# A hybrid decoder block on eight cores: the SSM input u goes from its stage straight into blocked rows, and the states of own tokens are made in one step

**Profiler page.** The page is one execution under the profiler, slowest core; times in us unless marked ns, Lnnn a source line. Parts: engine busy times, 40 slices in busy tenths (PEclk is TensorE's granted clock), DMA queues, the critical chain, the costliest instruction groups (busy, mean ns, idle before and its releaser), DMA issues.

```text
span 803.7 us, 6930 instructions; the slowest of 8 cores (797.9 to 803.7 us)
## 1 busy us (share of the span) xinstructions
PE 588.8 (73%) x2836; PEld 214.8 (27%) x2836; DVE 182.4 (23%) x456; ACT 69.2 (9%) x133; POOL 114.8 (14%) x148
## 2 busy tenths in 40 slices
PE   5899738799849949699886666676656666666655
PEld 2453224244334414233231111111111111111111
DVE  2870006959429503710010000000000000000001
ACT  2310011111012104001010000000000000000000
POOL 4838632507104000000000000000000000000000
PEclk9999959989969978899989999999999999999999
DMA  9999963847957876999999999999999999999995
GB/s 258 336 331 319 328 226 106 254 150 239 298 173 251 287 239 185 342 337 347 335 329 346 345 347 329 340 345 347 335 336 345 346 343 323 345 346 347 328 340 199
DMA packets 47983, 241.10 MB, mean 300 GB/s; under 512 B 15052, under 2 KB 16110, under 8 KB 20302
## 3 DMA queue, kind: packets, MB, share of 16 engines
q1 hardware_dynamic: 34144, 233.32, 86.5%
q10 hardware_dynamic: 13248, 5.83, 2.7%
q0 software_dynamic: 560, 1.51, 0.6%
HBM read 237.77 MB, written 2.88 MB: 299 GB/s over the span
## 4 chain that ended last, share of the span: by engine, by line
DMA 53%; PE 5%; ACT 0%; DVE 0%; DVEq 0%; issue 0%
DMA w_raw<-wstream 53%; PE main L941 4%; PE side L963 0%; PE side L1075 0%; DVE out_by_gain L905 0%; ACT out_squares L554 0%; DVEq L232 0%; PE side L981 0%; ACT stats L550 0%; DVE stats L813 0%
## 5 line engine op out<-in xcount | busy, mean ns | idle before, releaser
L941 PE MATMUL main<-w_raw,h_own 128*64 128x512 f32 x832 | 208.3, 629 | 63.1 <-DMA w_raw<-wstream 63.0
L941 PE MATMUL main<-w_raw,relu_squared 128*64 128x512 f32 x512 | 125.2, 611 | 70.1 <-DMA w_raw<-wstream 70.1
L934 PE MATMUL main<-h,w_raw 128*128 128x512 f32 (+1 forms) x320 | 127.9, 556 | 11.9 <-DMA w_raw<-wstream 11.9
L941 PEld LDWEIGHTS main<-w_raw,h_own 128*64 128x64 f32 x832 | 55.3, 143 | 194.2 <-issue 112.8
L934 PEld LDWEIGHTS main<-h,w_raw 128*128 128x128 f32 x320 | 59.4, 194 | 78.7 <-issue 66.3
L941 PEld LDWEIGHTS main<-w_raw,relu_squared 128*64 128x64 f32 x512 | 32.2, 137 | 162.5 <-DMA w_raw<-wstream 107.6
L811 DVE TENSOR_TENSOR out_by_gain<-main,gain_wide 128x512 f32<-128x512 f32 x4 | 2.8, 691 | 228.5 <-ACT out_squares L554 228.5
L764 DVE TENSOR_SCALAR product_stage<-main,stats 128x512 f32<-128x512 f32 x8 | 6.0, 751 | 188.8 <-PE main L941 188.8
L338 DVE TENSOR_TENSOR chain_tmp<-block_states,powers 128x112 f32<-128x112 f32 (+5 forms) x28 | 12.5, 448 | 105.7 <-ACT block_states L476 104.9
L941 PE MATMUL main<-w_raw,mixed 128*64 128x512 f32 x128 | 28.5, 595 | 2.1 <-DMA w_raw<-wstream 2.1
L1049 PE MATMUL side<-u_by_block,block_weights 128*64 128x64 f32 x256 | 11.6, 272 | 24.0 <-DMA u_by_block<-u_scratch 24.0
(11 more groups left out here) (197 smaller groups left out, 410.2 us busy)
## 6 DMA issues: line engine op xcount, KB each, us to landing
w_raw<-wstream SPq DMA_DIRECT2D x216, 1024.0 KB, 32.8
x<-x_t SPq DMA_DIRECT2D x8, 512.0 KB, 17.4
w_raw<-wstream SPq DMA_DIRECT2D x4, 512.0 KB, 19.4
u_scratch<-u_stage ACTq DMA_DIRECT2D x8, 256.0 KB, 10.5
u_by_block<-u_scratch ACTq DMA_DIRECT2D x4, 512.0 KB, 9.6
c_padded<-c_pad ACTq DMA_DIRECT2D x4, 256.0 KB, 12.7
b_bar<-b_rows POOLq DMA_DIRECT2D x1, 512.0 KB, 11.6
x_own<-x_own POOLq DMA_DIRECT2D x1, 512.0 KB, 11.3
```

The source lines that it names most:

```text
L934: ins = mm(banks[m], w[:, c], H[:, k, tokens], start=a and not (one_bank and m == 1), stop=z)
L941: ins = mm(bank[OWN * i:OWN * i + OWN], xk, w[:, BLK * i:BLK * i + BLK], start=first, stop=last)
```

**Timings so far.**

| | before |
|---|---|
| time, median of 2 runs | 806.29 us (805.3 to 807.28) |
| profiled execution, its time | 805.72 us |
| profiled execution, span of the slowest core | 803.7 us (cores 797.9 to 803.7) |
| PE / DVE / ACT / POOL busy | 588.8 / 182.4 / 69.2 / 114.8 us |
| DMA | 241.10 MB, mean 300 GB/s |
| TensorE's waits for weights at line 941 | 135.2 us |
| a weight transfer of 1 MB, issue to landing, median | 32.8 us |
| TensorE busy between 80 and 320 us | 187.6 us |

**Task.**

```python
h = RMSNorm_pre(x);  z = h @ W_in    # q | k | v | u | gate_attn | gate_ssm
# A: sliding-window (128) attention with sinks and partial rotary -> o_attn
# B: 64 groups x 16 channels of u, 64 complex states for each group
bu = einsum('blgc,gpc->blgp', u, B_bar)         # re and im
x_t = a * x_(t-1) + bu_t                        # associative scan over 512 tokens
y  = Re(C x) + D * u;  y = gelu(y)
zg = y @ w_glu;  o_ssm = zg[:1024] * sigmoid(zg[1024:])
m  = sigmoid(gate_attn) * (o_attn @ Wb[:1024]) + sigmoid(gate_ssm) * (o_ssm @ Wb[1024:])
x  = x + RMSNorm_post(m @ W_out)
x  = x + RMSNorm_post(W_down relu(W_up RMSNorm_pre(x))^2)
```

**Patch.** u goes from its stage in SBUF into `u_by_block` by 16 transfers a pair that SyncE issues in the queue of the weights, with no DRAM between; the rows of own tokens are made from it by eight shuffles and one product with a 0/1 mask on VectorE. The carry into own blocks is folded in six doubling steps in place of three and a gather with powers of 64. The states of all own tokens come from one step of eight operations on 512 elements, with the powers of `a` laid out by ScalarE, in place of eight steps that follow each other. The attention products get PSUM banks of their own (those of u), GLU comes ahead of them, and the places of the stages among the units move.

```diff
+    order += [("glu", b, k) for b in (1, 0) for k in range(6)]
     order += of("attn", [0], 8)
-    order += [("glu", b, k) for part in (range(6), range(6, 8)) for b in (1, 0) for k in part]
+    order += [("glu", b, k) for b in (1, 0) for k in range(6, 8)]
...
-TABLE_AT = [12, 14, 17, 19, 26, 28, 36, 38]
-V_AT = [15, 23, 34, U_LAST + 6]
-BU_AT = [16, 24, 35, U_LAST + 7]
+TABLE_AT = [9, 12, 17, 21, 33, 35, 38, 41]
+V_AT = [15, 23, 36, U_LAST + 6]
+BU_AT = [n + 1 for n in V_AT]
 CHAIN_AT = [n + 1 for n in V_AT]
-Y_AT = [22, 32, 44, GLU_END - 2]
-UG_AT = [U_END[p] + 4 for p in range(3)] + [U_LAST + 2]
-C_SIGN_AT = [8, 25, 35, 47]
+Y_AT = [22, 30, 43, GLU_END - 3]
+UG_DONE = [U_END[0] + 3] + [U_END[p] + 2 for p in range(1, PAIRS)]
+C_SIGN_AT = [8, 26, 34, 47]
 Y_READ_AT = U_LAST + 3
-ROPE_AT = 30
-VT_AT = 30
-S_AT = [39, 41]
-PT_AT = [43, 45]
-PV_AT = [44, 46]
-FOLD_STEPS, GATHER, SPREAD_STEPS = 3, 3, 3
-CHAIN_STEPS = FOLD_STEPS + 1 + SPREAD_STEPS + L
-CHAIN_PARTS = ((0,), (1, 2), (3, 4), (5, 6), (7, 8), (9, 10), (11, 12), (13, 14))
+ROPE_AT = 21
+VT_AT = 20
+S_AT = [42, 44]
+PT_AT = [46, 48]
+PV_AT = [47, 49]
+FOLD_STEPS, SPREAD_STEPS = 6, 3
+CHAIN_STEPS = FOLD_STEPS + SPREAD_STEPS + 1
+CHAIN_PARTS = ((0, 1), (2, 3, 4, 5), (6, 7, 8), (9,))
...
-            return main[:, 2 + j % 2]
+
+            return main[:, JOBS[j][1]] if JOBS[j][0] == "attn" else main[:, 2 + j % 2]
...
-            if s < GATHER:
+            if s < FOLD_STEPS:
                 d = 1 << s
-                src, dst, k, n = V[:, :, :, d - 1:PRE:2 * d], V[:, :, :, 2 * d - 1:PRE:2 * d], (8, 9, 10)[s], PRE // (2 * d)
-            elif s <= GATHER + SPREAD_STEPS:
-                j = s - GATHER - 1
+                n = (28, 14, 7, 3, 2, 1)[s]
+                last = PRE - 2 * d * (n - 1)
+                src, dst, k = V[:, :, :, last - 1 - d:PRE - d:2 * d], V[:, :, :, last - 1:PRE:2 * d], 8 + s
+            else:
+                j = s - FOLD_STEPS
                 d = 1 << j
                 src, dst, k, n = V[:, :, :, PRE - 1:NB - 1 - d], V[:, :, :, PRE - 1 + d:NB - 1], 8 + j, L - d
-            else:
-                i = s - GATHER - 1 - SPREAD_STEPS
-                src = XS[:, :, :, i - 1] if i else V[:, :, :, PRE - 1:NB - 1]
-                dst, k, n = XS[:, :, :, i], L - 2, L
...
+        def own_states(step, p):
+            tt, v = nc.vector.tensor_tensor, nc.vector
+            ab = slice(PAIR_TILES * p, PAIR_TILES * (p + 1))
+            xr, xi = (V[:, :, r, PRE - 1:NB - 1].unsqueeze(2).to_broadcast([P, PAIR_TILES, L, L]) for r in range(2))
+            ar, ai = (UP[r][:, :, ab].rearrange("p i s -> p s i").unsqueeze(3).to_broadcast([P, PAIR_TILES, L, L])
+                      for r in range(2))
+            t1, t2 = (t[:].rearrange("p (s i k) -> p s i k", i=L, k=L) for t in (T1, T2))
+            yr, yi = XS[:, :, 0], XS[:, :, 1]
+            first = step.inc(tt(t1, xr, ar, ALU.mult))
+            second = step.inc(tt(t2, xi, ai, ALU.mult))
+            v.wait_ge(dve_step, first)
+            added = step.inc(tt(yr, yr, t1, ALU.add))
+            v.wait_ge(dve_step, added)
+            first = step.inc(tt(t1, xr, ai, ALU.mult))
+            taken = step.inc(tt(yr, yr, t2, ALU.subtract))
+            v.wait_ge(dve_step, first)
+            added = step.inc(tt(yi, yi, t1, ALU.add))
+            v.wait_ge(dve_step, taken)
+            second = step.inc(tt(t2, xi, ar, ALU.mult))
+            v.wait_ge(dve_step, second)
+            return tt(yi, yi, t2, ALU.add)
...
+            def u_by_block(p):
+                if p:
+                    sp.wait_ge(bu_done, p)
+                for c in range(2):
+                    sp.wait_ge(u_staged, 2 * p + c + 1)
+                    for g in range(8):
+                        sp.dma_start(UG[:, 8 * c + g], UST[SSM_C * g:SSM_C * (g + 1), c].rearrange("c (i k) -> c i k", i=L)
+                                     ).then_inc(ug_landed, 16)
...
+            pairs = list(range(PAIRS))
             for n in range(4, N_UNIT):
+                if pairs and SLOT_WAIT[n] >= 2 * UG_DONE[pairs[0]]:
+                    u_by_block(pairs.pop(0))
                 unit(n)
...
-            def u_store(p):
+            def u_own(p):
                 for c in range(2):
                     act.wait_ge(u_staged, 2 * p + c + 1)
-                    act.dma_start(u_dram[(2 * p + c) * P:(2 * p + c + 1) * P].rearrange("c i k -> c (i k)"),
-                                  UST[:, c]).then_inc(u_stored, 16)
                     copy(UOWN[:, 2 * p + c].rearrange("p (i k) -> p i k", i=L),
                          UST[:, c].rearrange("p (i k) -> p i k", i=L)[:, :, PRE:NB]).then_inc(u_own_ready, 1)
-                act.wait_ge(u_own_ready, 2 * p + 2)
-                act.dma_start(u_own_dram[2 * p * P:2 * (p + 1) * P].rearrange("(c p) t -> p c t", p=P),
-                              UOWN[:, 2 * p:2 * p + 2]).then_inc(u_own_stored, 16)
-            def u_by_block(p):
-                act.wait_ge(u_stored, 32 * (p + 1))
-                if p:
-                    act.wait_ge(v_done, p)
-                act.dma_start(UG[:], u_dram[2 * p * P:2 * (p + 1) * P].rearrange("(g c) i k -> (c i) g k", c=SSM_C)
-                              ).then_inc(ug_landed, 16)
-                act.wait_ge(u_own_stored, 16 * (p + 1))
-                if p:
-                    act.wait_ge(bu_done, p)
-                else:
-                    act.wait_ge(u_rows_zeroed, 1)
-                act.dma_start(UGO[L - 1:P:L], u_own_dram[2 * p * P:2 * (p + 1) * P].rearrange("(g c) t -> c g t", c=SSM_C)
-                              ).then_inc(u_own_landed, 16)
...
+                if n == 7:
+                    act.wait_ge(powers_ready, 1)
+                    for r in range(2):
+                        for i in range(L):
+                            ins = copy(UP[r][:, i], PW[:, r, L - 2 - i if i < L - 1 else L])
+                    ins.then_inc(rising_ready, 1)
...
+            def own_rows(p):
+                v.wait_ge(ug_landed, 256 * (p + 1))
+                if p:
+                    v.wait_ge(bu_done, p)
+                for i in range(L):
+                    by = L - 1 - i
+                    moved = [x - by if x % L >= by else x for x in range(32)]
+                    ins = nc.vector.stream_shuffle(UGO[:, :, L * i:L * (i + 1)], UG[:, :, PRE:NB], moved)
+                link(ins)
+                rows = UGO[:, :, 0:OWN - L].rearrange("p g (i k) -> p g i k", k=L)
+                within = COLS[:, WITHIN:WITHIN + L - 1].unsqueeze(1).unsqueeze(3).to_broadcast([P, SSM_G // PAIRS, L - 1, L])
+                tt(rows, rows, within, ALU.mult).then_inc(u_rows_ready, 1)
```

More of the change, by code:

```diff
@@ L79, in schedule @@
             jobs.append((kind, b, at[0], at[-1]))
-    return order, jobs
+    return order, sorted(jobs, key=lambda j: j[0] == "attn")
 ORDER, JOBS = schedule()
 N_UNIT = len(ORDER) // 2
+BANK_JOBS = len(JOBS) - 2
 JOB_OF = {(k, b): j for j, (k, b, _, _) in enumerate(JOBS)}
@@ L157, in build @@
 def build(nc, wstream, xT, x_own, gains, gain_rows, params, b_rows, c_pad, consts, cols, out):
-    u_dram = nc.dram_tensor("u_scratch", [SSM_W, L, NB], F32, kind="Internal").ap()
-    u_own_dram = nc.dram_tensor("u_own_scratch", [SSM_W, OWN], F32, kind="Internal").ap()
     base = (nc.sbuf_base + 31) // 32 * 32
@@ L188, in build @@
     TMP = at("pool_tmp", [512], 160)
-    T1 = at("chain_tmp1", [PAIR_TILES * 2 * PRE // 2], 162)
+    T1 = at("chain_tmp1", [512], 162)
     QSH = at("q_shuffled", [HEADS, OWN], 162)
     XO = at("x_own", [2, BLK], 162)
-    T2 = at("chain_tmp2", [PAIR_TILES * 2 * PRE // 2], 164)
+    T2 = at("chain_tmp2", [512], 164)
     KSH = at("k_shuffled", [KEYS], 164)
@@ L199, in build @@
     YP = at("y_own", [CT, OWN], 172)
-    PW = at("powers", [2, 12, ST], 174)
+    PW = at("powers", [2, 14, ST], 174)
     SQ2 = at("out_squares", [2, BLK], 174)
-    PW64 = at("powers_of_64", [2, 6, ST], 177)
+    UP = [at("rising_powers_re", [L, ST], 177.5), at("rising_powers_im", [L, ST], 206.75)]
     A = [at(f"param{k}", [ST], 178.5 + 0.125 * k) for k in range(12)]
@@ L227, in build @@
     OP = at("o_attn", [8, OWN], 204.75)
-    assert 206.75 * 1024 + base <= nc.sbuf_usable_end
+    assert 207.75 * 1024 + base <= nc.sbuf_usable_end
     RCOL, SS, STD, SX, STDX, R2 = 0, 1, 3, 4, 6, 7
-    D_SKIP, SINK, EPS_C = 0, 8, 16
+    D_SKIP, SINK, EPS_C, WITHIN = 0, 8, 16, 17
     with ExitStack() as ctx:
@@ L242, in build @@
         bank_read = [sem("bank_read0"), sem("bank_read1")]
+        attn_read = sem("attn_read")
         staged, turned = sem("staged"), sem("turned")
@@ L252, in build @@
         pool_step, dve_step = sem("pool_step"), sem("dve_step")
-        p64_first, p64_ready = sem("p64_first"), sem("p64_ready")
+        powers_ready, rising_ready = sem("powers_ready"), sem("rising_ready")
         ab_ready, ab_turned, tt_ready = sem("ab_ready"), sem("ab_turned"), sem("tt_ready")
```

(55 more changed lines are left out.)

**Predicted.** TensorE was taken to set the pace in the middle stretch, the weights stream to bind to the end. 806 - 42 - 6 + 12 = 770 us, said as 773 us because TensorE's own work and the stream bind some; range 750 to 798.

**Effect.** New time over old: 0.9415, so faster.

The kernel after takes 760.54 us (median of 11 runs) against 806.29 us (10 runs); the ratio is 0.9415, with a 95% interval of 0.9379 to 0.9451. It is 5.9% faster. The profiled execution took 758.7 us, with a span of 756.8 us against 803.7 us.

What follows compares the result with a forecast made beforehand.

Steps and rivals of the forecast that it cites:

- TensorE's waits in the middle stretch: Middle stretch: TensorE sets the pace; waits 24.0 us on u_by_block, 12.3 own states, 10.8 transposed probabilities, 7.6 block weights.
- the reason given for the source: u's path: the change removes the round trip through DRAM, and with it ScalarE's blocking waits on the stores.
- one term of the sum: Pairs 1, 2 and 3: u transfers stand in SyncE's queue behind weights, 4 us each, 12 us back.
- The waits that were to go: TensorE, middle stretch: 24.0 us on u, 10.8 on transposed probabilities, 7.6 on block weights; 42.4 us counted off.
- ScalarE's waits on the stores: ScalarE: its copies of block weights and probabilities were taken to sit behind these waits; 10.8 + 7.6 us counted off.
- The strongest case for a slower kernel: Pairs 1 to 3: u waits behind a deep weights queue, 20 us three times; about 818 us; chance of slower 0.08.
- Half of 12.3 us was to go: TensorE's waits on own states: half of 12.3 us saved, as the chain is to end sooner.
- VectorE's work was to stay equal: VectorE: eight operations 8.5 us against eight steps 16 us a pair; shuffles, mask, folds 9 us against gather 3.4 us.
- the loss to the stream, at 3 us net: TensorE's own work and the weights stream bind some of what comes free: 773 us said in place of 770.

**Why the prediction was right, and where it was not.**

The prediction gave 773 us, with a range of 750 to 798 us; the median is 760.54 us. The direction and its source, TensorE's waits in the middle stretch, were right; the reason given for the source was not, and one term of the sum had nothing behind it.

**The main cause.** The kernel is 5.9% faster mainly because u no longer travels in ScalarE's queue, beside the deep queue of the weights, but is issued by SyncE into the queue of the weights. Three kernels show it that are otherwise as the changed one. With u stored in DRAM and loaded back as before, but both by SyncE, the kernel took 758.5 us (0.9444 of before, against 0.9415 for the change); with the direct transfers issued by ScalarE it took 780.1 us (0.9711); with both, DRAM and ScalarE's queue, 799.4 us (0.9833). The load of u landed in 6.4 to 47.6 us before, and the transfers in 3.2 us in the median after. TensorE takes its instructions in order, so each wait for u stopped the weights' products too, and the ring of weights filled up behind it: after the wait of 13.2 us for the third pair's u, DMA moved 37 GB/s over 10 us. In the kernel before, moving only the transfer of u to SyncE brought 4.8 of the 5.9%.

**The waits that were to go.** The prediction counted off 24.0 us on u, 10.8 us on the transposed probabilities and 7.6 us on the block weights. The trace after shows 0, 0.8 and 0: 41.6 of 42.4 us. The latter two were put down to ScalarE's waits on the stores. For the probabilities this holds in the main: with only the transfer of u_by_block moved to SyncE, the wait on them was 3.4 us. For the block weights the prediction had the wrong cause. What held ScalarE until 101.3 us, just ahead of their copy, was the issue of the small load of own rows, 24.6 us in the first pair, while the load of u was under way in the same queue. With u's transfer moved to SyncE the same issue took 0.6 us, and the wait on block weights was gone.

**The reason.** The prediction said that the change takes the round trip through DRAM away. It does, but this is not what paid: with the round trip kept, in SyncE's queue, the kernel took 758.5 us, the same within the intervals.

**The step that failed.** Twelve microseconds were to come back, 4 us each for three pairs, as u stands in SyncE's queue behind weights already issued. TensorE waited 0 us for u after. Only VectorE waited, 15.0 us in two places, for rows that are not needed at once. Without this term the sum was 806 - 42 - 6 = 758 us, 2.5 us from the measured time; that it comes so near is luck in part, as it also leaves out two terms that all but cancel (below: 9.9 us more of waits for weights, 11.1 us less of TensorE's busy time). The queue of the weights was taken to be the dangerous place and a queue beside it the safe one; in this kernel it was the other way round. The strongest case for a slower kernel, 818 us by waits of 20 us in each of three pairs, rested on the same thought; the longest landing of any transfer was 15.7 us on the slowest core, and no core waited for u.

**Own states.** Half of 12.3 us was to go, and 7.2 us went. VectorE's work was to stay equal and fell from 182.4 to 172.9 us: an operation on 512 elements took 0.69 us, not the 1.06 us read from an operation on PSUM, so a pair's own states take 5.8 us in eight operations, against 13.4 us in eight steps, the first two products not counted. This is worth more than its share of the waits before shows: the change also put the outputs earlier, and there, with the eight steps put back alone, TensorE waited 22.8 us for them in place of 5.1 us, and the kernel took 0.956 of before against 0.9415 (one run, no interval). The new places alone, with the old scan and the old transport, made the kernel 1.2% slower. The transfer of u_by_block by SyncE alone gave 0.9516, and the other parts together give the last per cent: the short scan pays for the early places.

**Where the waits' time ended.** TensorE's waits on other engines and on u fell from 59.6 to 14.0 us, or by 45.6 us; in that is 3.2 us more on GpSimd (4.9 to 8.1 us), whose first table is now wanted at unit 9 and not 12. Waits for weights rose by 9.9 us (147.1 to 157.0 us), since the stream binds sooner. TensorE's busy time fell by 11.1 us (588.8 to 577.7 us). Together that is 46.8 us, and the span fell by 46.9 us. The prediction named the loss to the stream, at 3 us net, and left out the gain in busy time: the mean granted clock rose from 0.946 to 0.973. In the 10 us from 110 us on, in which TensorE stood waiting for the first pair's u until 118.0 us, the granted clock was 0.50, the lower of its two levels (1.2 GHz of 2.4), and it was 0.86 in the 10 us behind it; in the same 10 us after, with no such wait ahead of them, it was 1.00. The products of u_by_block took 314 ns in the median before and 222 ns after. The Trainium skill, "TensorE: Matmul & The Clock Gate", section "What's actually happening", names these two levels, and the trace agrees.

**Not tried.** What it is in SyncE's queue that helps is not taken apart. While SyncE deals with u it issues no weights: for 20.1 us in the first pair after, at whose end, from 75 to 80 us, DMA moved only 94 GB/s, where before it moved 274 GB/s and the load of u was still under way. So u gains a place in the one queue, and an end to the weights that compete with it, and ScalarE is rid of it; no run had u in ScalarE's queue with the weights held back, or in SyncE's without the pause. With the direct transfers on ScalarE, a part of the loss is that it came to the third pair's 4.2 us after u was staged. Nor was the kernel before run with nothing changed but its two legs through DRAM moved to SyncE; that this would take most of the gain is inferred from the four paths that were measured.

**What to carry to other kernels.**

When a deep stream of large transfers keeps the DMA engines full, try a small transfer that the critical path wants in the queue of that stream, issued at a point where the ring is full, before giving it a queue of its own (here 3.0 to 3.9% of the time); look at its time from issue to landing, not at its bytes. Where the issuing engine also computes, its waits and its issues hold up everything behind them, and such waits show in the profile under the name of that engine's next result. Stages moved among the weights, some earlier, made this kernel 1.2% slower until the chain that they wait for was shorter.

**What the runs showed of the hardware.**

- A load of 512 KB in ScalarE's queue took 47.6 us to land while the DMA engines were full with weights in SyncE's queue (the longest of the four loads of each core: 45.4 to 48.7 us), and some 10 us in the median; the same load in SyncE's queue took 4.0 to 7.7 us, but SyncE had issued no weights for up to 20 us before it, and on the first pair the DMA engines were all but idle (35 GB/s) when it was issued.
- An estimate of why: in the count of packets that the profile gives, weights went in pieces of 233.32 MB / 34144 = 6.8 KB, which one of 16 engines moves in 0.32 us at 345 GB/s in all. The load has 2048 rows of 256 bytes, 128 for each engine. If one piece of the weights goes between any two of the rows, the load needs 128 x 0.32 = 41 us. The Trainium skill, "DMA: Bandwidth & Descriptors", section "Queues, rings and completion order", says that each DMA engine takes turns between the queues that have work, a packet at a time, with some 9 to 17 descriptors in a packet. By that rule the estimate holds if a turn takes as many pieces from either queue, and the 47.6 us agree with it in size. No run changed the size of the rows, and the same load landed in 25.4 us at most on one core of a run in which u went by way of ScalarE's queue; the mechanism is argued and not shown.
- In one execution of one program, the eight cores differed by 37.7 us (750.5 to 788.2 us) with u by way of DRAM in a queue of its own, and by 8.8 us with the same path in SyncE's queue.
- Issuing a direct transfer of 32 KB cost SyncE 0.60 us in the median and 7.9 us at most. Issuing a load of 64 KB held ScalarE for 24.6 us while a load of 512 KB was under way in its queue, and for 0.6 us when there was none.
- With u by way of DRAM in SyncE's queue, 41.2 us of standing still on SyncE, in four pieces of up to 18.7 us, did not show in the time.
